# One table set for each normalisation, and the gate phase dissolved into its neighbours

**Profiler page.** The page is one execution under the profiler, slowest core; times in us unless marked ns, Lnnn a source line. Parts: engine busy times, 40 slices in busy tenths (PEclk is TensorE's granted clock), DMA queues, the critical chain, the costliest instruction groups (busy, mean ns, idle before and its releaser), DMA issues. The chain is left out here.

```text
span 1854.5 us, 35038 instructions
## 1 busy us (share of the span) xinstructions
PE 1726.0 (93%) x13375; PEld 1660.2 (90%) x13375; DVE 986.5 (53%) x2217; ACT 827.0 (45%) x1819; POOL 84.9 (5%) x145
## 2 busy tenths in 40 slices
PE   5999978887999999999989999789789999999997
PEld 5999968786799999999989988688669999999997
DVE  5376456766654334445464843676675434445354
ACT  5224645666443333334342365466563433333343
POOL 0020110001000000000001010100200000000000
PEclk8999989997999999999999999899889999999998
DMA  5321100005365333322043210000166633223211
GB/s 171 99 87 41 46 5 1 1 1 121 110 99 125 90 89 86 117 80 85 0 140 85 87 46 2 4 1 2 47 123 114 125 88 88 85 90 114 70 46 48
DMA packets 128695, 132.56 MB, mean 71 GB/s; under 512 B 32630, under 2 KB 95522, under 8 KB 128584
## 3 DMA queue, kind: packets, MB, share of 16 engines
q1 hardware_dynamic: 128584, 131.09, 26.4%
HBM read 121.40 MB, written 9.66 MB: 71 GB/s over the span
## 5 line engine op out<-in xcount | busy, mean ns | idle before, releaser
L367 PE MATMUL bank<-arena 128*128 128x272 f32 (+2 forms) x3364 | 975.7, 290 | 12.3 <-DVE arena L411 8.5
L369 PE MATMUL bank<-arena 128*128 128x272 f32 (+2 forms) x3364 | 973.4, 289 | 0.0
L368 PE MATMUL bank<-arena 128*128 128x272 f32 (+2 forms) x3364 | 968.9, 288 | 0.0
L367 PEld LDWEIGHTS bank<-arena 128*128 128x128 f32 x3364 | 636.7, 189 | 16.4 <-issue 11.5
L368 PEld LDWEIGHTS bank<-arena 128*128 128x128 f32 x3364 | 637.6, 190 | 1.9 <-issue 1.9
L369 PEld LDWEIGHTS bank<-arena 128*128 128x128 f32 x3364 | 637.5, 190 | 0.0
L411 DVE TENSOR_TENSOR arena<-sbuf,arena 128x512 fp32r<-128x512 f32 x280 | 190.3, 689 | 294.0 <-ACT arena L407 293.9
L407 ACT CAST arena<-sbuf 128x512 fp32r<-128x512 f32 x280 | 170.5, 618 | 320.7 <-PE bank L369 316.6
L3255 DVE TENSOR_TENSOR arena<-sbuf,arena 128x544 fp32r<-128x544 f32 x88 | 63.7, 724 | 132.7 <-ACT arena L3182 132.7
L407 ACT CAST arena<-arena 128x512 fp32r<-128x512 f32 (+1 forms) x112 | 68.1, 620 | 146.5 <-PE bank L369 140.2
L3182 ACT CAST arena<-sbuf 128x544 fp32r<-128x544 f32 x88 | 56.9, 647 | 156.1 <-PE bank L369 151.1
(11 more groups left out here) (413 smaller groups left out, 1947.9 us busy)
## 6 DMA issues: line engine op xcount, KB each, us to landing
sbuf<-in_w_gate_up SPq DMA_DIRECT2D x176, 256.0 KB, 3.1
arena<-in_w_in SPq DMA_DIRECT2D x92, 256.0 KB, 2.7
sbuf<-in_w_down SPq DMA_DIRECT2D x88, 256.0 KB, 2.7
arena<-in_w_in SPq DMA_DIRECT2D x32, 260.0 KB, 2.7
sbuf<-in_w_out SPq DMA_DIRECT2D x32, 256.0 KB, 4.9
sbuf<-in_state_gdn_S SPq DMA_DIRECT2D x8, 512.0 KB, 6.5
out_s_S<-sbuf SPq DMA_DIRECT2D x8, 512.0 KB
arena<-in_x_prompt SPq DMA_DIRECT2D x4, 512.0 KB, 7.0
```

Source lines behind the costliest of these rows:

```text
L367: pe.matmul(out, wH, hH, start=first, stop=False)
L368: pe.matmul(out, wH, hL, start=False, stop=False)
L369: return pe.matmul(out, wL, hH, start=False, stop=last)
```

**Starting point.**

| what | value |
|---|---|
| time, median of 3 (lowest to highest) | 1856.17 us (1855.4 to 1857.33) |
| the profiled execution: time, span | 1856.25 us, 1854.5 us |
| TensorE (PE) busy | 1726.0 us, 93% |
| VectorE, ScalarE, GpSimd busy | 986.5, 827.0, 84.9 us |
| mean granted clock of TensorE | 0.965 of full |
| longest wait of TensorE from 100 to 240 us, and from 1000 to 1160 us | 4.2 us each, a weight pass for the low parts on VectorE |
| wait of TensorE for the Ln of the totals, each layer | 0.9 us |
| last evacuation of the input phase, first layer | VectorE, starts at 248.05 us, 0.88 us for two |

**Computes.**

```python
h = rmsnorm(x, norm1_w)
proj = h @ w_in                      # ONE projection, 16 column groups
# mLSTM heads: matrix memory C, normaliser n, running maximum m
logi = ml_i + ml_i_bias; logf = log_sigmoid(ml_f + ml_f_bias)
h_ml, C, n, m = mlstm_scan(q, k * DK**-0.5, v, logi, logf, C0, n0, m0)
y_ml = head_norm(sigmoid(ml_o) * h_ml, ml_norm_w)
# gated DeltaNet heads: a causal convolution of 4 taps, then the delta rule
conv = silu(sum(full[:, j:j + T] * cw[j] for j in range(4)))
new_buf = full[:, T:]                # the last three rows, an output
q = l2norm(cq) * DK**-0.5; k = l2norm(ck); v = cv
g = -exp(gd_A_log) * softplus(gd_a + gd_dt_bias); beta = sigmoid(gd_b)
o_gd, S_gd = gdn_scan(q, k, v, g, beta, S_gd0)
y_gd = head_norm(o_gd, gd_norm_w) * silu(gd_g)
# HGRN2 heads
sz = sigmoid(hg_f)
logf_hg = log(lb + (1 - lb) * sz); k_hg = (1 - lb) * (1 - sz)
o_hg, S_hg = hgrn_scan(silu(hg_q), logf_hg, k_hg, hg_i, S_hg0)
y_hg = head_norm(o_hg, hg_norm_w) * silu(hg_g)
x = x + concat(y_ml, y_gd, y_hg) @ w_out
gate, up = split(rmsnorm(x, norm2_w) @ w_gate_up)
x = x + (silu(gate) * up) @ w_down
```

**Modification.** The gate phase is gone. Its gate sums and softplus run in the input phase, behind flat units of the third block; its transposes of the last rows become two "turn" units; their store runs in the recurrence; the HGRN2 gate's Silu comes in two parts at the end of the input phase, and its weighting goes to GpSimd. The clearing of the padded tiles and states moves to GpSimd in the recurrence.

In the input phase the table set of Exp and Ln is loaded once ahead of each of three norms (the fourth follows another), the sigmoid of `hgF` moves from the first flat block to the third, the squares of the second norm move behind a later unit, and the fourth convolution tile that ran in the first block moves to the second. The first feature group takes one more slab between the totals and the wait for their logarithm.

In the recurrence the decays, the start of the inverse and the attention of the first chunk come ahead of the HGRN2 clamp, its keys, its logarithm and the scaling of the mLSTM keys.

```diff
                 mm.then_inc(slabs.used(k), 1)
 
 
+def weigh_gate(pool, m, i):
+
+    g = m.tokp[:, i, 2, OG2:OG2 + H * DKH].rearrange("p (h n) -> p h n", h=H)
+    return pool.tensor_tensor(g, g, bc(layer_rows(m)["hgw"].unsqueeze(1), P, H, DKH), ALU.mult)
+
+
...
     rstd, rcol = m.take(TOK), m.take(8)
+    fy, ab, pos = m.take(NT, 8), m.take(NT, 8), m.take(NT, 4)
+    lastT = m.lastT = m.view(m.hT_at, GT * P)
     assert m.top <= m.hT_at + KT * TOK
     m.top = keep
 
@@ -527,6 +535,7 @@
     FLAT = ((1, GD_G, 520), (0, ML_VO, 520), (2, HG_IG, 512))
     widths = [512] * NF + [w for _, _, w in FLAT]
...
     parts = ExitStack()
 
 
@@ -536,9 +545,10 @@
     units, flat_units = [], [(n, p) for n in range(len(FLAT)) for p in range(NT)]
     while flat_units:
         at = len(units)
-        units.append(("norm", at // 4 - 1) if at in (4, 8, 12, 16) else ("flat", flat_units.pop(0)))
-    norm_sq = [m.view(bufs_at + i * SEQ, SEQ) for i in range(2)]
-    low_part = m.view(bufs_at + 2 * SEQ, GROUP)
+        units.append(("norm", at // 4 - 1) if at in (4, 8, 12, 16) else
+                     ("turn", (15, 19).index(at)) if at in (15, 19) else ("flat", flat_units.pop(0)))
+    norm_sq = [m.view(bufs_at + GROUP + i * SEQ, SEQ) for i in range(2)]
+    low_part = m.view(bufs_at, GROUP)
 
     def last_unit(n):
 
@@ -621,10 +631,12 @@
                 mm = pe.matmul(m.bank[7][0:n, HALF + i:HALF + i + 1], m.sq_sum[:, i * P:i * P + n], m.c("ones")[:, 0:1],
                                start=True, stop=True)
             mm.then_inc(sig["total"], 1)
+            ready(EARLY)
+            part(EARLY, range(6))
             pe.wait_ge(sig["rstd_ln"], 4)
-            for k in range(EARLY):
+            for k in range(EARLY + 1):
                 part(k, SPARE)
-            for k in range(EARLY, KT):
+            for k in range(EARLY + 1, KT):
                 ready(k)
                 part(k, range(8))
 
...
+                if kind == "turn":
+                    pe.wait_ge(sig["last_taken"], 2)
+                    n = (4, 2)[what]
+                    for half in range(2):
+                        for k in range(n):
+                            mm = pe.transpose(m.bank[2 * (u % 4) + half][0:27, k * P:(k + 1) * P],
+                                              last[:, 8 * what + n * half + k, :], m.c("ident"))
+                        mm.then_inc(sig["bank_done"], 1)
+                    continue
                 if kind == "norm":
                     for half in range(2):
...
+                        turned(u, what)
+                        continue
                     n, p = what
                     place, _, width = FLAT[n]
                     if p == END and n + 1 < len(FLAT):
                         for k in range(7):
                             split(k, NF + n + 1, width=widths[NF + n + 1])
                     unit(u, ORDER[p], place, width // 2)
-                    if 2 * PER + NT * n + p < GT:
-                        convolve(2 * PER + NT * n + p)
+                    if (n, p) in LATE_TILES:
+                        convolve(2 * PER + LATE_TILES.index((n, p)))
                     behind(n, p)
                     if p == END and n + 1 < len(FLAT):
                         split(7, NF + n + 1, (sig["bank_done"], 2 * last_unit(n) + 2), widths[NF + n + 1])
...
@@ -805,6 +829,8 @@
 
             def norm(u, a):
 
+                if a in (0, 1, 3):
+                    nc.scalar.preload_act_table_set(EXP_LN)
                 for half in range(2) if a >= 0 else ():
                     act.wait_ge(sig["bank_done"], 2 * u + half + 1)
                     act.activation(norm_sq[half], m.bank[2 * (u % 4) + half][:, :], ACT.Ln, bias=EPS
@@ -812,7 +838,19 @@
                 for half in range(2) if a >= 0 else ():
                     act.wait_ge(sig["first_banks_read"], 2 * (u // 4 * 2) + 4 + half + 1)
                     act.activation(norm_sq[half], norm_sq[half], ACT.Exp, scale=-0.5).then_inc(sig["inverse_norm"], 1)
-                squares(a + 1)
+                if a == 3:
+                    act.wait_ge(sig["small_loaded"], 7 * 16)
+                    act.activation(rows["negA"], rows["negA"], ACT.Exp).then_inc(sig["decay_rates"], 1)
+                    act.wait_ge(sig["fy_abs"], 1)
+                    act.activation(ab, ab, ACT.Exp, scale=-1.0).then_inc(sig["fy_ln"], 1)
+                    act.wait_ge(sig["fy_ln"], 1)
+                    act.activation(ab, ab, ACT.Ln, bias=1.0).then_inc(sig["fy_ln"], 1)
+                if a != 0:
+                    squares(a + 1)
+
+            def silu_gates(tiles):
+                x = m.tokp[:, tiles, 2, OG2:OG2 + H * DKH]
+                return act.activation(x, x, ACT.Silu)
 
             def activations(n, p):
                 if (n, p) == (0, 2):
...
@@ -820,7 +858,8 @@
                     act.wait_ge(sig["first_banks_read"], 4 + 4 * NF)
                     act.wait_ge(sig["last_banks_read"], 4 + 4 * NF)
                     act.activation(m.hgF[:, 0:2, :], m.hgF[:, 0:2, :], ACT.Silu)
-                    act.activation(m.hgF[:, 2:4, :], m.hgF[:, 2:4, :], ACT.Sigmoid)
+                elif (n, p) == (1, 0):
+                    squares(1)
                 elif p == 1 and n > 0:
 
                     act.wait_ge(sig["first_banks_read"], banks_read(False, last_unit(n - 1)))
@@ -832,6 +871,21 @@
                     else:
                         x = m.tokp[:, :, 0, O0:O0 + H * DKM]
                         act.activation(x, x, ACT.Sigmoid)
+                        act.activation(m.gates[:, :, BETA:BETA + 4], m.tokp[:, :, 1, B1:B1 + 4], ACT.Sigmoid)
+                        act.activation(m.hgF[:, 2:4, :], m.hgF[:, 2:4, :], ACT.Sigmoid)
+                elif (n, p) == (2, END - 1):
+
+                    u = FIRST + units.index(("flat", (n, p)))
+                    act.wait_ge(sig["tap_added"], CONV - 1)
+                    act.activation(m.gdC.rearrange("p t n -> p (t n)"), sacc.rearrange("p t b n -> p (t b n)"), ACT.Silu)
+                    act.wait_ge(sig["first_banks_read"], banks_read(False, u))
+                    act.wait_ge(sig["last_banks_read"], banks_read(True, u))
+                    silu_gates(slice(0, 3))
+                    silu_gates(slice(NT - 1, NT)).then_inc(sig["hg_silu"], 1)
+                elif (n, p) == (2, END):
+                    act.wait_ge(sig["first_banks_read"], banks_read(False, last_unit(n)))
+                    act.wait_ge(sig["last_banks_read"], banks_read(True, last_unit(n)))
+                    silu_gates(slice(3, 4))
 
             def squares(a):
                 if 2 * a >= 2 * H:
...
@@ -908,6 +960,48 @@
 
             def low(k, n, freed=None, width=512):
                 slabs.low(dve, k, n, width)
+
+            def turned(u, g):
+
+                n = (4, 2)[g] * P
+                if g == 0:
+                    for b in range(2):
+                        dve.wait_ge(sig[f"conv{b}_stored"], GT // 2)
+                    dve.wait_ge(sig["inverse_norm"], 2 * H)
+                for half in range(2):
+                    dve.wait_ge(sig["bank_done"], 2 * u + half + 1)
+                    at = 8 * g * P + half * n
+                    dve.tensor_copy(lastT[0:27, at:at + n], m.bank[2 * (u % 4) + half][0:27, 0:n]
+                                    ).then_inc(sig["last_banks_read"], 1)
+
+            def gate_sums(n, p):
+                t0 = m.tokp
+                if (n, p) == (2, 1):
+                    dve.wait_ge(sig["small_loaded"], 7 * 16)
+                    dve.wait_ge(sig["first_banks_read"], banks_read(False, last_unit(1)))
+                    dve.wait_ge(sig["last_banks_read"], banks_read(True, last_unit(1)))
+                    dve.tensor_tensor(m.gates[:, :, LI:LI + 4], t0[:, :, 0, I0:I0 + 4],
+                                      bc(rows["ibias"].unsqueeze(1), P, NT, 4), ALU.add)
+                    dve.tensor_tensor(fy[:, :, 0:4], t0[:, :, 0, F0:F0 + 4], bc(rows["fbias"].unsqueeze(1), P, NT, 4),
+                                      ALU.add).then_inc(sig["fy_ready"], 1)
+                    dve.tensor_tensor(fy[:, :, 4:8], t0[:, :, 1, A1:A1 + 4], bc(rows["dtb"].unsqueeze(1), P, NT, 4),
+                                      ALU.add).then_inc(sig["fy_ready"], 1)
+                    dve.wait_ge(sig["fy_ready"], 2)
+                    dve.scalar_tensor_tensor(out=ab, in0=fy, scalar=-1.0, in1=fy, op0=ALU.mult, op1=ALU.max
+                                             ).then_inc(sig["fy_abs"], 1)
+                    dve.tensor_scalar(m.gates[:, :, LF:LF + 4], fy[:, :, 0:4], 0.0, None, ALU.min
+                                      ).then_inc(sig["fy_clipped"], 1)
+                    dve.tensor_scalar(pos, fy[:, :, 4:8], 0.0, None, ALU.max).then_inc(sig["fy_clipped"], 1)
+                elif (n, p) == (2, END - 1):
+                    dve.wait_ge(sig["decay_rates"], 1)
+                    dve.tensor_scalar(rows["negA"], rows["negA"], -1.0, None, ALU.mult).then_inc(sig["rates_negated"], 1)
```

(155 more changed lines are left out.)

**Predicted.** TensorE, busy for 93% of the span, was taken to set the time, so only its waits could go: 7 + 4 + 1 + 0.9 = 13 us a layer, 26 over two, less 2; 1856 - 24 = 1832 us, 8 in 10 between 1823 and 1844.

**After the run.** Change in run time: -0.51%.

The changed kernel takes 1848.15 us (median of 6 runs, 1842.76 to 1849.2), against 1856.75 us for the kernel before (6 runs, 1853.79 to 1858.49). The ratio is 0.9949, with a 95% interval from 0.9934 to 0.9965: faster by half a per cent, about 9 us, where 24 us had been forecast. The profiled execution took 1849.04 us and has a span of 1847.2 us; before, 1856.25 and 1854.5 us.

What follows compares the result with a forecast made beforehand.

Steps and rivals of the forecast that it cites:

- new waits: Allowance over the whole kernel: 2 us taken off the summed gain of 26 us over two layers.
- The switch to the second flat block: Switch from first to second flat weight block: TensorE's 4.2 us waiting and 2.8 us lost clock go, 7 us a layer.
- The gate phase: Last bank's evacuation to first sums, 8 us: some 2.7 us remain, transposes move into the stream; net gain 4 us a layer.
- The wait for the logarithm of the totals: TensorE's wait at the totals: filled with a further slab, gaining 0.9 us a layer.
- the third term: Start of the recurrence: VectorE copies sums and subtracts decays sooner, forget clamp and logarithm come later; net gain 1 us a layer.
- the way to the other side: First chunk: ScalarE blocks on level decays, and the switch gap only moves to the next switch; about 1861 us, slower 0.05.

**Why the prediction was wrong.**

It forecast 1832 us, from 13 us a layer less 2 in all for new waits; the kernel took 1848.15 us. Its steps one by one, the gains read from the starts of the same TensorE matmuls before and after:

The switch to the second flat block was put at 7 us a layer, a wait of 4.2 us and the low clock behind it. From just ahead of the switch to just behind it the gain grows from 3.44 to 10.34 us in layer one (a matmul that started at 195.31 us starts at 184.97) and from 4.05 to 10.93 us in layer two, 6.9 us in each. TensorE is busy through the switch at a granted clock of 1.00, where it had stood from 184 to 187 us and then run at 0.50 and 0.87. The mechanism and the size were right. About 1 us of it goes again in each layer at the next norm unit, where TensorE now waits 0.8 us for the squares of the second norm, which the change had moved behind a later unit. Each table load on ScalarE takes 1.28 us in these traces; the Trainium skill, in "ScalarE: Activation LUTs", section "What ACT_TABLE_LOAD costs", states about 1283 ns, and the trace agrees.

The gate phase was put at 4 us a layer, its transposes paid for in the input phase. From the last matmul of the input phase to the first sum of the recurrence it was 8.1 and 8.9 us in the two layers, and it is 2.7 and 2.4 us now; the rest of the input phase, which now holds the transposes, loses 1.3 us in each. The net gain is 4.1 and 5.1 us. Right.

The wait for the logarithm of the totals, at the start of the input phase, was put at 0.9 us a layer. It is gone in both; the gain where the switch begins, which holds it, is 3.4 us in layer one (1.0 us of it from ahead of the totals) and 0.1 us in layer two. Both differences go with the clock: in the first layer the granted clock over some 21 us around and behind the totals rose from 0.92 to 1.00, in the second that of the 15 us around the totals fell from 0.87 to 0.81, which is 0.9 us. The sum of these three steps was 11.9 us a layer; it measures 13.3 and 11.1 us.

The step that failed is the third term, "the start of the recurrence ... 1 us net", put down as a gain. It measures a loss: 6.0 and 5.7 us in the two layers from the first sum to the inverse's first Y copy on ScalarE, 7.0 and 6.8 us up to the end of chunk 0. The prediction had counted how much sooner VectorE reaches the decays, and set the later forget clamp and logarithm against that. It had not followed what waits behind them in ScalarE's queue, although it named that very block as the way to the other side, and gave it little weight. In the changed kernel VectorE makes the differences of the decay levels only behind an update of the inverse that waits 5.0 us for TensorE; ScalarE, which takes its instructions in order, stands 4.8 us before the Exp of those levels; and both a VectorE product that reads the Exp and the next copies of the inverse, which sit behind it in ScalarE's queue, come late for TensorE, which waits 2.75 us there. From the first sum to the first of those copies the first chunk takes 20.9 us, where it took 14.9 us.

That this order is the main cause of the outcome was shown three ways. With the differences put ahead of that one update, and nothing else touched, the kernel took 1836.94 us. With the whole old order of the first chunk put back it took 1836.55 us. The kernel before, given only the new order, took 1872.08 us, against 1856.51 us. So the change holds two parts that pull apart: everything else brings about 20 us, and the new order of the first chunk takes 10 to 11 us of them away. There is a second stand of ScalarE, 4.9 us before the first chunk's logarithm, with the first copy of the inverse behind it. With this copy moved ahead of the logarithm as well, the kernel took 1835.65 us, about as much as with the old order: rearranging the first chunk brought nothing in the time that these runs could tell from the old order.

The Trainium skill, in "PSUM — Partial Sum Buffer", section "Engine vs sequencer instructions", calls the queues of ScalarE, VectorE and GpSimd strict first in, first out. The traces agree: in the changed kernel ScalarE's first copy of the inverse runs at 254.22 us, behind the logarithm and a scaling, though TensorE's transposes that it copies had ended at 251.0 us; with the copy moved ahead of them it ran at 250.89 us.

Even with the differences put first the kernel is 20 us faster, not 24. In that run's trace the input and gate phases bring 13.9 and 12.0 us, where 11.9 each had been forecast, and the two recurrences lose 4.2 us (2.9 of it in chunk 0) and 1.7 us where the forecast had 1 us of gain each. Why is settled in part: with the copy of the inverse moved ahead of the logarithm too, layer one is 13.5 us ahead at the first sum and still 13.3 us at the end of chunk 0. The later losses stay open. One lies outside the recurrence: between the sample tokens and the sums of the second norm the same instructions took 64.8 and 65.5 us in the changed kernel, at a granted clock of 0.95, and 63.4 and 64.2 us with the differences put first, at 0.97. So 2.7 of the 12.7 us between these two profiled executions lie there and not in the first chunk; whether the order of the first chunk brings the lower clock is not shown.

**What to carry to other kernels.**

When work is pulled forward on one in-order engine, follow each item that is now later to the engine that waits for it, and ask what else stands behind that wait in its queue: the price is that of the whole queue, not of the item. Between two independent pieces on an engine, put the one whose inputs are there ahead of the one that still waits, above all if another engine needs its result. And where a change has several parts, time the risky one alone: here one swapped pair was worth more than what the whole change had gained.

**What the runs showed of the hardware.**

VectorE's instructions took longer while GpSimd cleared tiles beside it. With the old order put back, the two instructions of VectorE that make `f` (128 by 512 words, one input tile) took 3.08 us while GpSimd ran memsets, a copy and a product one after the other from 242.98 to 246.4 us; in the kernel before the same pair took 1.00 us, and in the changed kernel with its new order, after the clears, 0.99 us. Over both layers single ones took 935 to 2222 ns there, and 540 to 548 ns before. The Trainium skill, in "SBUF — State Buffer", section "SBUF: two separate sides", states that VectorE, in an instruction of a two-port mode, or with two inputs in SBUF against a GpSimd instruction that reads SBUF, and GpSimd share a pair of ports as an exclusive lock for whole instructions, so that the loser blocks. That VectorE was blocked fits; but 2222 ns is more than its own 540 ns and any one GpSimd instruction there (at most 0.89 us) together, so it would have lost the lock to several in a row. That the lock is the cause is not shown.

A wait of TensorE cost more than its own length. Before, the 4.2 us of waiting at the switch were followed by 3 us at a granted clock of 0.50, the lower of its two levels (1.2 of 2.4 GHz), and 10 us at a mean of 0.87; without the wait the clock stayed at 1.00, and the gain was 6.9 us. The clock is low in the first chunk too, where TensorE waits often: in the changed kernel it was busy for 14.26 of the 24 us from 243 to 267 us, at a granted clock of 0.69; before, for 13.27 of the 17 us from 256 to 273 us, at 0.75.
